# The RWKV key norm on all channels instead of on one value per head and token

## The chip, the cores and the metric

The kernel runs on one core of a Trainium2 chip. The metric is the device time of one execution in microseconds (us). The core has five engines with queues of their own, which run side by side and wait for each other by semaphores: TensorE (PE in the profile; its weight loads are PEld), VectorE (DVE), ScalarE (ACT), GpSimd (POOL) and SyncE (SP), which here only issues the weight DMAs. Matrix products land in PSUM, which has eight banks; everything else lies in SBUF, 128 partitions wide.

## What is computed

The whole program is two transformer blocks over 512 tokens of width 1024. The change lies in the second block's RWKV time mix, in the norm of the key. There are 16 heads of 64 channels, and each head's key vector is divided by its length at every token:

```python
heads = lambda t: t.reshape(B, S, RWKV_HEADS, RWKV_HEAD).astype(f32)
kk = heads(k * k_k)
kk = kk / jnp.maximum(jnp.sqrt(jnp.sum(kk * kk, axis=-1, keepdims=True)), 1e-12)
k = k * (1.0 + (a - 1.0) * k_a)
y = wkv7_scan(r_h, heads(decay), k_h, v_h, -kk, kk * a_h)
```

## The kernel before

The program is written out by hand, one instruction list per engine, in five functions under `nc.Block()`. All PSUM results go through numbered jobs: `job` and `twice` (lines 398 to 405) number them in the order in which PE makes them, `bank_use` gives job j one of the eight banks in turn, `claim` lets PE wait until the bank's last user is read, `fill` marks it full, and `wait_full` and `wait_read` let other engines wait for either. So a job that is taken out of the list shifts the bank of every later one.

The RWKV part is a loop of four passes, q = 0 to 3 (line 1058 for PE, 1672 for ACT, 2323 for DVE, 1926 for POOL). A pass takes four heads, 256 channels, as two tiles (n = 0, 1) of 128 channels by 512 tokens, so two heads share a tile. First PE makes the projections of k, r and v, two tiles each, with `to_channels`: eight steps of three 512-column products per tile. Their weights are split into a high and a low part: ACT copies the high part (`weights_hi`), DVE subtracts it to get the low part (`weights_lo`), both inside `stream_to`, one piece ahead; PE can't begin a projection before the low part of its piece is there (`take_piece`, line 788). Each finished projection is copied out of PSUM by ACT (`to_mix`, two copies) and mixed with the token before by DVE (`mix`, line 2289), through two buffers `z_pad` and `z_c` in turn.

The key norm goes through all engines. ACT squares k times its gain into `t1_q` (lines 1679 and 1683). PE sums the squares by head with `by_head` (line 978): eight products with two columns each leave 16 sums per partition, tokens on the partitions (job "ss"). DVE takes the maximum with 1e-24 (line 2345), ACT the root (1694), DVE the reciprocal (2349), all on a 128x16 tile `kk_stat`. PE spreads the 16 values back over channels and tokens with `spread` (line 986): eight small products for each tile n (jobs "kk"). DVE multiplies k, its gain and the spread factor into `kk_q` (line 2355). From `kk_q` follow, still on DVE, the update of k (2358), `av_q`, the operands `b_h` and `k_h` (2363, 2364, the semaphore "operands_ready"), `a_r`, the bonus product and "operands_ready" again (2373).

Between these steps on DVE's queue stand the group-norm scaling of the pass before (`norm_scale`, 2347, passes 1 to 3), the mix of r1 (2350) and the low part of v1's weights (2351). When `norm_scale` is done, POOL runs two instructions on 128x1024 (`scale_output`, 1919 to 1924), and PE transposes their result between the projections v0 and v1 (`rwkv_out`, 1077). After v1 PE transposes the operands (1080 to 1083) and, when both "operands_ready" are there, starts the small 64-wide products "low" and "gram" (1084 on), behind which the rest of the pass lies as one chain of products.

Of the kernel before, what the change touches and what calls it, by code (L numbers as in the profile page):

```python
# [99 lines left out]
def build_program(nc, d, x_saved, out):  # L100

    with ExitStack() as ctx:
        sems = {}

        def sem(name):
            if name not in sems:
                sems[name] = ctx.enter_context(nc.semaphore(name))
            return sems[name]
# [289 lines left out]
        def job(*key):  # L398
            J[key] = total[0]
            total[0] += 1  # L400

        def twice(q, *kinds):
            for kind in kinds:
                for n in range(2):
                    job(q, kind, n)

        for q in range(4):
            twice(q, "decay", "a")
            if q == 0:
                job(q, "k", 0)  # L410
            job(q, "k", 1)
            job(q, "r", 0)
            job(q, "ss")
            job(q, "r", 1)
            twice(q, "kk")
            job(q, "v", 0)
            if q:
                twice(q - 1, "out")
            job(q, "v", 1)
            twice(q, "tb", "tk", "low")  # L420
            for c in range(TT):
                for x in range(2):
                    job(q, "gram", c, x)
            twice(q, "tv")
            job(q, "bonus")
            for lev, kinds in enumerate((("pa", "pb"), ("pa", "pb", "pd"), ("pa", "pd"))):
                for g in range(2):
                    for kind in kinds:
                        job(q, kind, g, lev)
            for g in range(2):  # L430
                job(q, "pd", g, 3)
                job(q, "x0", g)
            for g in range(2):
                job(q, "mx", g)
                job(q, "mu", g, 0)
            twice(q, "ta")
            for g in range(2):
                job(q, "my", g, 0)
                job(q, "mz", g)
            for g in range(2):  # L440
                job(q, "mu", g, 1)
                job(q, "g", g)
            for g in range(2):
                job(q, "my", g, 1)
            for c in range(TT):
                job(q, "w", c)
            for g in range(2):
                for z in range(2):
                    job(q, "e", g, z)
            twice(q, "s")  # L450
            if q < 3:
                job(q + 1, "k", 0)
            twice(q, "y")
            job(q, "st")
# [305 lines left out]
        def _(pe):  # L760
# [217 lines left out]
            def by_head(j, src):  # L978

                claim(pe, j)  # L980
                for c in range(TT):
                    for n in range(2):
                        ins = mm(ps(j)[:, 4 * c + 2 * n:4 * c + 2 * n + 2], src[:, n, c * P:(c + 1) * P], head_sel)
                fill(j, ins)
# [73 lines left out]
            for q in range(4):  # L1058
# [8 lines left out]
                to_channels(J[q, "k", 1], h_both)  # L1067
                to_channels(J[q, "r", 0], h_both)
                pe.wait_ge(sem("kk_squares"), 2 * (q + 1))
                by_head(J[q, "ss"], t1_q)  # L1070
                to_channels(J[q, "r", 1], h_both)
                pe.wait_ge(sem("kk_scale"), q + 1)
                for n in range(2):
                    spread(J[q, "kk", n], kk_stat, n)
                to_channels(J[q, "v", 0], h_both)
                if q:
                    rwkv_out(q - 1)
# [321 lines left out]
        def _(act):  # L1399
# [272 lines left out]
            for q in range(4):  # L1672
                for kind, dst, bias in (("decay", lw_q, "w0"), ("a", av_q, "a0")):
                    for n in range(2):
                        j = J[q, kind, n]
                        wait_full(act, j)
                        read(j, run(dst[:, n, :], ps(j), ACT.Sigmoid, bias=params(bias, 2 * q + n)))
                act.wait_ge(sem("mixed"), 3 + 6 * q + 1)
                run(t1_q[:, 0, :], k_q[:, 0, :], ACT.Square, scale=params("k_k", 2 * q)).then_inc(sem("kk_squares"), 1)
                mix_of(q, "k", 1)  # L1680
                stream_to(J[q, "r", 0])
                act.wait_ge(sem("mixed"), 3 + 6 * q + 2)
                run(t1_q[:, 1, :], k_q[:, 1, :], ACT.Square, scale=params("k_k", 2 * q + 1)).then_inc(sem("kk_squares"), 1)
                act.wait_ge(sem("decay_sums"), q + 1)
                run(pi_q, b_q, ACT.Exp, bias=stat[:, 33:34], scale=-LOG_DECAY)
                run(pp_q, pp_q, ACT.Exp, bias=stat[:, 32:33], scale=LOG_DECAY)
                run(last_p, b_q.rearrange("p n (c t) -> p (n c) t", t=CHUNK)[:, :, CHUNK - 1], ACT.Exp, scale=LOG_DECAY)
                run(pm_q, b_q, ACT.Exp, bias=stat[:, 32:33], scale=LOG_DECAY).then_inc(sem("decays_ready"), 1)
                mix_of(q, "r", 0)
                stream_to(J[q, "r", 1])  # L1690
                if q:
                    root("gn", q - 1, stat[:, 56:72], stat[:, 56:72])
                wait_read(act, J[q, "ss"])
                run(kk_stat, kk_stat, ACT.Sqrt).then_inc(sem("kk_root"), 1)
                mix_of(q, "r", 1)
                mix_of(q, "v", 0)
                stream_to(J[q, "v", 1])
                if q:
                    rwkv_out(q - 1)
                mix_of(q, "v", 1)  # L1700
                if q:
                    act.wait_ge(sem("gates_ready"), q)
                for kind, dst in (("tb", b_tok), ("tk", k_tok), ("tv", v_tok)):
                    for n in range(2):
                        j = J[q, kind, n]
                        wait_full(act, j)
                        read(j, run(dst[:, :, n * P:(n + 1) * P],
                                    ps(j).rearrange("p (c x) -> p c x", c=TT), ACT.Copy))
                for lev in range(3):
                    for g in range(2):  # L1710
                        to_pair(J[q, "pa", g, lev], g, pw_even if lev == 1 else pw_odd)
                    if lev == 0:
                        stream_to(ra(q + 1, "k") if q < 3 else base["kcvc"])
                for g in range(2):
                    to_heads(J[q, "x0", g], x_a[:, 2 * g:2 * g + 2, :, 0:DH].rearrange("p c h v -> p (c h) v"))
                for g in range(2):
                    to_pair(J[q, "mx", g], g, inv)
                    to_pair(J[q, "mu", g, 0], g, mid)
                for n in range(2):
                    j = J[q, "ta", n]  # L1720
                    wait_full(act, j)
                    read(j, run(x_a[:, :, 2 * n:2 * n + 2, DH:P],
                                ps(j).rearrange("p (c x k) -> p c x k", c=TT, x=2), ACT.Copy))
                phase_loads(act, "ln", L_LN[q])
                for g in range(2):
                    to_pair(J[q, "mu", g, 1], g, mid)
                    copy_out(J[q, "g", g], g_q[:, 2 * g:2 * g + 2, :].rearrange("p c x -> p (c x)"))
                for c in range(3):
                    copy_out(J[q, "w", c], w_a[:, c].rearrange("p h x -> p (h x)"))
                y_out(q)  # L1730
                if q < 3:
                    mix_of(q + 1, "k", 0)
                    stream_to(J[q + 1, "k", 1])
                for x in range(2):
                    wait_read(act, J[q, "y", x])
                run(sq_q, y_q, ACT.Square).then_inc(sem("gn_squared"), 1)
# [230 lines left out]
        def _(dve):  # L1967
# [355 lines left out]
            for q in range(4):  # L2323
# [16 lines left out]
                    norm_sums(q - 1)  # L2340
                mix_of(q, "r", 0)
                stream_to(J[q, "r", 1])
                j = J[q, "ss"]
                wait_full(dve, j)
                read(j, ts(kk_stat, ps(j)[:, 0:16], 1e-24, None, ALU.max))
                if q:
                    norm_scale(q - 1)
                dve.wait_ge(sem("kk_root"), q + 1)
                dve.reciprocal(kk_stat, kk_stat).then_inc(sem("kk_scale"), 1)
                mix_of(q, "r", 1)  # L2350
                stream_to(J[q, "v", 0])
                for n in range(2):
                    j = J[q, "kk", n]
                    wait_full(dve, j)
                    read(j, stt(kk_q[:, n, :], k_q[:, n, :], params("k_k", 2 * q + n), ps(j), ALU.mult, ALU.mult))
                for n in range(2):
                    wait_read(dve, J[q, "kk", n])
                then(stt(k_q, t2_q, 1.0, k_q, ALU.add, ALU.mult))
                then(tt(av_q, kk_q, av_q, ALU.mult))
                dve.wait_ge(sem("decays_ready"), q + 1)  # L2360
# [392 lines left out]
```

## Time and profile before

| | us |
|---|---|
| runs of the kernel before | 1728.4, 1731.57, 1734.35 (median 1731.57) |
| the profiled execution | 1728.88 |
| its span, first to last instruction | 1726.7 |
| share of the chain that ended last | PE 80%, DVE 11% |
| a pass of the RWKV loop, q = 1 (506.90 to 612.28 in the chain) | 105 |

All times in rows count from the start of the span. A row of the order of time has a start, a length, an engine, the line (a helper's line where a helper issues the instruction: 763 is `mm`, 1410 is ACT's `run`, 1989, 1992 and 1996 are `tt`, `stt` and `ts` of DVE), what is written and read, and a count where neighbours are merged; in brackets stands how long the engine was idle before, and who ended the wait.

### The profile page before, as it was taken

Reading aid. Unit: us, or ns where it says so; the run is one execution under the profiler, and the core shown is the slowest. Engines: PE = TensorE matmul, PEld = TensorE weight load, DVE = VectorE, ACT = ScalarE, POOL = GpSimd, SP = SyncE. Lnnn points to the kernel's source line nnn. Section 1 sums busy time; section 2 is a strip of 40 time slices with the busy share of each in tenths; the row PEclk is TensorE's granted clock in tenths of the full one; section 3 lists DMA queues with packets and bytes.
Section 4 is the critical chain, followed back from the end, with each engine's and each line's share of the span. In section 5 each row is a group of like instructions: output and inputs, shape, how many; then the busy total and the mean of one; then the engine's idle time right before and its main releaser. Section 6 shows DMA issues by size and latency. Waiting matters only on the chain.

```text
span 1726.7 us, 34048 instructions
## 1 busy us (share of the span) xinstructions
PE 1632.1 (95%) x14730; PEld 1344.4 (78%) x14730; DVE 891.7 (52%) x1587; ACT 704.2 (41%) x1272; POOL 117.5 (7%) x87
## 2 busy tenths in 40 slices
PE   6899999869999999998999999999999999999998
PEld 5788757758979788796878777778887788888786
DVE  3556334527466483753124687744243777777223
ACT  5443245435253342632323687642223533333222
POOL 0003000001212232132000000000000000000000
PEclk9999969989999999998899999999999999999999
DMA  6222202242011010214212100032342232333131
GB/s 204 74 74 74 97 1 67 81 138 74 10 50 34 27 51 10 59 25 107 50 49 74 50 2 2 13 98 90 97 141 87 86 98 98 98 98 98 61 110 74
DMA packets 110660, 122.11 MB, mean 71 GB/s; under 512 B 21512, under 2 KB 94600, under 8 KB 110384
## 3 DMA queue, kind: packets, MB, share of 16 engines
q1 hardware_dynamic: 102880, 103.72, 19.5%
q10 hardware_dynamic: 7632, 16.22, 2.9%
q8 instruction: 118, 1.93, 0.5%
q14 instruction: 30, 0.25, 0.0%
HBM read 115.73 MB, written 4.19 MB: 69 GB/s over the span
## 4 chain that ended last, share of the span: by engine, by line
PE 80%; DVE 11%; issue 3%; ACT 2%; DMA 2%; ACTq 1%; SPq 0%; DVEq 0%
PE bank L763 77%; PE bank L773 3%; DVE arena L1992 2%; DVE weights_lo L1989 2%; DVE arena L1989 2%; ACT arena L1410 2%; DVE ff_c L1992 1%; DVE act_lo L1989 1%; DVE ff_c L1989 1%; DMA weights<-in_w_in 1%; DMA arena<-in_x 1%; ACTq L644 1%; DVE ff_c L1997 1%; DVE act_t L1989 1%; DMA arena<-in_c_rwkv 1%
## 5 line engine op out<-in xcount | busy, mean ns | idle before, releaser
L1410 ACT ACTIVATE arena<-bank 128x512 f32<-128x512 f32 (+6 forms) x427 | 237.2, 575 | 602.7 <-PE bank L763 569.5
L763 PE MATMUL bank<-h_hi,weights_hi 128*128 128x512 f32 (+1 forms) x1008 | 405.6, 402 | 19.3 <-DVE weights_lo L1989 17.6
L1989 DVE TENSOR_TENSOR weights_lo<-weights,weights_hi 128x1024 fp32r<-128x1024 f32 (+1 forms) x190 | 240.3, 1266 | 318.3 <-ACT weights_hi L1410 306.7
L763 PE MATMUL bank<-arena 64*64 64x64 f32 (+6 forms) x7586 | 384.8, 253 | 20.1 <-issue 10.3
L763 PE MATMUL bank<-h_lo,weights_hi 128*128 128x512 f32 (+1 forms) x1008 | 397.5, 394 | 0.0
L763 PE MATMUL bank<-h_hi,weights_lo 128*128 128x512 f32 (+1 forms) x1008 | 397.1, 394 | 0.0
L763 PEld LDWEIGHTS bank<-arena 64*64 64x64 f32 (+3 forms) x7586 | 310.1, 143 | 71.2 <-issue 57.7
L1410 ACT ACTIVATE weights_hi<-weights 128x1024 fp32r<-128x1024 f32 (+1 forms) x190 | 200.1, 1054 | 191.3 <-PE bank L763 181.8
L763 PEld LDWEIGHTS bank<-h_hi,weights_hi 128*128 128x128 f32 (+1 forms) x1008 | 192.0, 190 | 70.8 <-DVE weights_lo L1989 22.9
L763 PEld LDWEIGHTS bank<-h_hi,weights_lo 128*128 128x128 f32 (+1 forms) x1008 | 191.7, 190 | 41.2
L763 PEld LDWEIGHTS bank<-h_lo,weights_hi 128*128 128x128 f32 (+1 forms) x1008 | 192.3, 191 | 37.8
L1989 DVE TENSOR_TENSOR arena<-bank,arena 128x512 f32<-128x512 f32 (+1 forms) x156 | 83.9, 573 | 64.6 <-ACT arena L1410 44.1
L1410 ACT ACTIVATE arena<-arena,stat 128x128 f32<-128x128 f32 (+4 forms) x172 | 101.4, 595 | 27.1 <-PE bank L763 26.9
L2072 DVE CUSTOM_DVE_ANT_0 arena<-bank,arena 128x128 f32<-128x128 f32 (+3 forms) x160 | 71.8, 488 | 70.2 <-PE bank L763 57.7
L773 PEld LDWEIGHTS bank<-const,arena 128*128 128x128 f32 x552 | 60.7, 142 | 27.6 <-issue 13.2
L773 PE MATMUL bank<-const,arena 128*128 128x128 f32 x552 | 78.4, 281 | 2.1 <-DVE arena L1992 1.6
L763 PE MATMUL bank<-weights_hi,act_hi 128*128 128x512 f32 x176 | 69.9, 397 | 6.2 <-DVE weights_lo L1989 6.2
L1989 DVE TENSOR_TENSOR arena<-arena 128x128 f32<-128x128 f32 (+3 forms) x126 | 70.5, 573 | 6.3 <-ACT arena L1410 3.5
L763 PE MATMUL bank<-weights_hi,act_lo 128*128 128x512 f32 x176 | 69.6, 395 | 0.0
L763 PE MATMUL bank<-weights_lo,act_hi 128*128 128x512 f32 x176 | 69.6, 395 | 0.0
L1992 DVE SCALAR_TENSOR_TENSOR ff_c<-arena,par,ff_c 128x512 f32<-128x512 f32 x88 | 66.2, 752 | 3.1
L1989 DVE TENSOR_TENSOR arena<-arena,bank 128x512 f32<-128x512 f32 x48 | 33.0, 687 | 61.2 <-PE bank L763 60.8
(173 smaller groups left out, 1721.4 us busy)
## 6 DMA issues: line engine op xcount, KB each, us to landing
weights<-in_w_in SPq DMA_DIRECT2D x41, 1024.0 KB, 5.3
weights<-in_ffn_up SPq DMA_DIRECT2D x22, 1024.0 KB, 5.1
weights<-in_ffn_down SPq DMA_DIRECT2D x10, 1024.0 KB, 5.1
weights<-in_w_out SPq DMA_DIRECT2D x8, 1024.0 KB, 5.2
weights<-in_w_in SPq DMA_DIRECT2D x16, 256.0 KB, 4.5
weights<-in_w_branch_rwkv SPq DMA_DIRECT2D x4, 1024.0 KB, 5.3
weights<-in_w_branch_nsa SPq DMA_DIRECT2D x4, 1024.0 KB, 5.2
arena<-in_x SPq DMA_DIRECT2D x4, 512.0 KB, 6.5
```

The lines of the kernel that those rows point to most:

```text
L644: act.dma_start(dst, src).then_inc(sem("loaded_" + name), 16)
L763: return pe.matmul(o, w, x, start=first, stop=last)
L773: ins = pe.transpose(ps(j)[:, i * P:(i + 1) * P], t, ident)
L1410: return act.activation(o, i, f, **kw)
L1989: return dve.tensor_tensor(o, a, b, op)
L1992: return dve.scalar_tensor_tensor(o, a, s, b, op0, op1)
L1997: return dve.tensor_scalar(o, a, s1, s2, op0, op1)
L2072: ins = dve.tensor_tensor_reduce(out=unit(probs, 4 * s + n)[:, 0:w], in0=ps(j)[:, at_:at_ + w], in1=table, scale=1.0, scalar=3.0e38, op0=A ...
```

## The change

The sum by head is made by a product with `head_ones`, the 128x128 matrix that is one where two channels belong to the same head. That leaves in every channel the sum of its head, for all 512 tokens, and needs no way back: root, maximum (now with 1e-12, after the root) and reciprocal are taken on all channels, in `t1_q`, two tiles of 128x512. The job "ss" becomes two jobs; the two jobs "kk", the spread products and PE's wait for the reciprocal go. ACT takes the root straight out of PSUM. On DVE the two products into `kk_q` move ahead of the mix of r1 and of v1's weights.

```diff
@@ -410,9 +410,8 @@
             job(q, "r", 0)
-            job(q, "ss")
+            twice(q, "ss")
             job(q, "r", 1)
-            twice(q, "kk")
             job(q, "v", 0)
@@ -1067,11 +1066,10 @@
                 pe.wait_ge(sem("kk_squares"), 2 * (q + 1))
-                by_head(J[q, "ss"], t1_q)
+                for n in range(2):
+                    claim(pe, J[q, "ss", n])
+                    fill(J[q, "ss", n], mm(ps(J[q, "ss", n]), head_ones, t1_q[:, n, :]))
                 to_channels(J[q, "r", 1], h_both)
-                pe.wait_ge(sem("kk_scale"), q + 1)
-                for n in range(2):
-                    spread(J[q, "kk", n], kk_stat, n)
                 to_channels(J[q, "v", 0], h_both)
@@ -1690,8 +1688,9 @@
                     root("gn", q - 1, stat[:, 56:72], stat[:, 56:72])
-                wait_read(act, J[q, "ss"])
-                run(kk_stat, kk_stat, ACT.Sqrt).then_inc(sem("kk_root"), 1)
+                for n in range(2):
+                    wait_full(act, J[q, "ss", n])
+                    read(J[q, "ss", n], run(t1_q[:, n, :], ps(J[q, "ss", n]), ACT.Sqrt))
                 mix_of(q, "r", 1)
@@ -2340,21 +2339,18 @@
                 stream_to(J[q, "r", 1])
-                j = J[q, "ss"]
-                wait_full(dve, j)
-                read(j, ts(kk_stat, ps(j)[:, 0:16], 1e-24, None, ALU.max))
                 if q:
                     norm_scale(q - 1)
-                dve.wait_ge(sem("kk_root"), q + 1)
-                dve.reciprocal(kk_stat, kk_stat).then_inc(sem("kk_scale"), 1)
+                for n in range(2):
+                    wait_read(dve, J[q, "ss", n])
+                then(ts(t1_q, t1_q, 1e-12, None, ALU.max))
+                then(dve.reciprocal(t1_q, t1_q))
+                for n in range(2):
+                    ins = stt(kk_q[:, n, :], k_q[:, n, :], params("k_k", 2 * q + n), t1_q[:, n, :], ALU.mult, ALU.mult)
+                m = mark(ins)
                 mix_of(q, "r", 1)
                 stream_to(J[q, "v", 0])
-                for n in range(2):
-                    j = J[q, "kk", n]
-                    wait_full(dve, j)
-                    read(j, stt(kk_q[:, n, :], k_q[:, n, :], params("k_k", 2 * q + n), ps(j), ALU.mult, ALU.mult))
-                for n in range(2):
-                    wait_read(dve, J[q, "kk", n])
+                after(m)
                 then(stt(k_q, t2_q, 1.0, k_q, ALU.add, ALU.mult))
                 then(tt(av_q, kk_q, av_q, ALU.mult))
```

## Rows read from the trace of the kernel before

**Rows 1.** The chain in order of time, pass 1: start, length, what.

```profile
506.90 0.69 ACT arena L1410
...
523.91 3.13 PE bank L763 x136
```

**Rows 2.** The same chain in pass 0: the first operand products.

```profile
420.52 4.59 PE bank L763 x192
```

**Rows 3.** Instructions of PE in order of time.

```profile
378.45 3.53 PE L763 MATMUL bank<-arena 64*128 64x512 f32 x8 [5.70 <-issue]
...
498.92 1.84 PE L763 MATMUL bank<-const,arena 128*128 128x2 f32 x16
...
507.64 1.97 PE L763 MATMUL bank<-const,arena 128*64 128x128 f32 x32 [1.33 <-DVE arena L2349]
...
515.91 0.48 PE L763 MATMUL bank<-h_hi,weights_hi 128*128 128x512 f32 x1
...
521.45 1.91 PE L773 MATMUL bank<-const,arena 128*128 128x128 f32 x16
```

**Rows 4.** Instructions of ACT: the root in passes 0 and 1, and two PSUM copies.

```profile
404.93 0.22 ACT L1410 ACTIVATE arena<-arena 128x16 f32<-128x16 f32 x1
...
505.79 0.20 ACT L1410 ACTIVATE arena<-arena 128x16 f32<-128x16 f32 x1
...
517.33 1.08 ACT L1410 ACTIVATE oa_t<-bank 128x512 f32<-128x512 f32 x2
```

**Rows 5.** Instructions of DVE in pass 1.

```profile
506.20 1.22 DVE L1989 TENSOR_TENSOR extra<-extra,stat 128x1024 f32<-128x1024 f32 x1
507.34 0.24 DVE L2349 RECIPROCAL arena<-arena 128x16 f32<-128x16 f32 x1
507.62 2.86 DVE L1992 SCALAR_TENSOR_TENSOR arena<-arena,par 128x512 f32<-128x512 f32 x1
510.40 3.42 DVE L1989 TENSOR_TENSOR weights_lo<-weights,weights_hi 128x1024 fp32r<-128x1024 f32 x1
513.74 1.39 DVE L1992 SCALAR_TENSOR_TENSOR arena<-arena,par,bank 128x512 f32<-128x512 f32 x2
515.25 1.22 DVE L1992 SCALAR_TENSOR_TENSOR arena<-arena 128x1024 f32<-128x1024 f32 x1
```

**Rows 6.** Instructions of DVE in pass 0.

```profile
407.07 0.75 DVE L1992 SCALAR_TENSOR_TENSOR arena<-arena,par 128x512 f32<-128x512 f32 x1 [1.65 <-ACT arena L1410]
...
410.67 1.23 DVE L1992 SCALAR_TENSOR_TENSOR arena<-arena 128x1024 f32<-128x1024 f32 x1
...
417.88 2.07 DVE L1992 SCALAR_TENSOR_TENSOR arena<-arena,par 128x512 f32<-128x512 f32 x3
```

**Rows 7.** Instructions of POOL in pass 1.

```profile
507.57 2.36 POOL L1923 TENSOR_TENSOR extra<-extra,arena 128x1024 f32<-128x1024 f32 x1 [38.15 <-DVE extra L1989]
510.00 2.73 POOL L1924 TENSOR_TENSOR extra<-extra,arena 128x1024 f32<-128x1024 f32 x1
```

**Rows 8.** DVE's groups by form: count, busy us, mean ns of one, idle before.

```profile
L2560 DVE RECIPROCAL stat<-stat 128x4 f32<-128x4 f32 x32 | 5.6, 174 | 0.1
...
L2051 DVE RECIPROCAL stat<-stat 128x1 f32<-128x1 f32 x12 | 1.8, 154 | 0.0
L2306 DVE RECIPROCAL stat<-stat 128x16 f32<-128x16 f32 x4 | 1.0, 253 | 8.9 <-ACT stat L1410 8.9
...
L1996 DVE TENSOR_SCALAR arena<-arena 128x1024 f32<-128x1024 f32 x1 | 0.7, 694 | 0.0
```

**Rows 9.** Two stretches behind idle PE: length, busy by engine, PEclk, DMA share, GB/s.

```profile
55.70:58.00 2.30, 2.30 (x10) 1.89 (x11) 1.60 (x2) 1.55 (x2) 0.00 (x0) 1.00 0.00 0
1601.27:1606.90 5.63, 5.63 (x13) 4.45 (x14) 1.08 (x1) 0.00 (x0) 0.00 (x0) 0.50 0.00 0
```

**Rows 10.** The first PE instruction of these two stretches.

```profile
55.70 0.50 PE L763 MATMUL bank<-h_hi,weights_hi 128*128 128x512 f32 x1 [3.24 <-DVE weights_lo L1989]
...
1601.27 0.79 PE L763 MATMUL bank<-weights_hi,act_hi 128*128 128x512 f32 x1 [3.67 <-DVE weights_lo L1989]
```

## The prediction

> **What bounds the kernel now.** I read the page first: TensorE (PE) makes most of the chain that ended last, VectorE (DVE) little (the shares stand in the table of the profile). A change that only takes work off PE would then pay, and one that lengthens DVE would be hidden; but these are averages, so I went to the chain in order of time around the touched code. The RWKV loop runs four times (passes q = 0 to 3). In pass 1 the chain leaves PE: from 506.90 it runs through ScalarE (ACT) and then DVE, and only at 523.91 returns to PE [rows 1]. Passes 2 and 3 show the same chain 105 and 209 us later. In pass 0 the chain stays on PE, but closely: the matmuls on the operands start at 420.52 [rows 2], and DVE's last operand (two of the three instructions from 417.88, pitch 0.66) is there at 419.2 [rows 6], so DVE has 1.3 us of slack. What a microsecond of DVE costs is therefore about a microsecond in passes 1 to 3, and in pass 0 all but 1.3.
>
> **PE.** Removed: 16 small products per pass that spread the 16 reciprocals, 1.97 us, and the 1.33 us wait in front of them [rows 3]. The eight products that sum the squares by head take 1.84 [rows 3]; in their place stand two 512-column fp32 products. Four such, of 64 rows, took 3.53 [rows 3], so two take 1.76: no change, and projection r1 still ends near 405.7 in pass 0 and 506.3 in pass 1 (where the wait before the spread products begins). Then v0 follows at once, 5.5 us like v1 (515.91 to 521.45) [rows 3]. PE thus gains 3.3 us per pass, but only up to v1, whose weights wait for DVE (below).
>
> **ACT.** The root on 128x16 (0.20 us) becomes two on 128x512 out of PSUM. Two such copies take 1.08 [rows 4]. Its table load stands in front of it before and after. Start 404.93 and 505.79, so the roots are there at 406.0 and 506.9 [rows 4]. Behind them on ACT stands the evacuation of r1, moved by 0.2 in pass 0 (406.1 for 405.86) and by 0.6 in pass 1; DVE wants it only after the reciprocal, so the new wait of ACT (for two sums instead of DVE's maximum) costs nothing.
>
> **DVE, before.** Pass 1: after the group-norm scaling (506.20) the 16-element reciprocal at 507.34, then the mix of r1, 2.86 us, and the low part of v1's weights, 3.42; then the two kk products, and at 515.25 the update of k [rows 5]. The first two are slow: the mix takes 0.75 in pass 0 [rows 6], and an instruction of the low part's shape 1.22 at 506.20 [rows 5]. In pass 1 they lie under two GpSimd (POOL) instructions, 507.57 to 512.73, and end 0.55 and 1.1 us after the one and the other [rows 7]. So 4.3 us of pass 1 is DVE waiting for POOL.
>
> **DVE, after.** The maximum on 128x1024, by an immediate, is 0.694 [rows 8]. The reciprocal of 128x1024 isn't in the trace. One of 1 column takes 154 ns, of 4 columns 174, of 16 columns 253, or 240 at 507.34: 5.5 to 6.6 ns for each further column from 4 to 16, 6.6 from 1 to 16 [rows 5, 8]. From both sides: at the lower end it streams like the 1024 columns at 506.20, 1.22; at the upper, 154 ns + 1023 x 6.7 = 7.0. I take 6.65 (6.35 ns a column), between the slopes, because the step from 4 to 16 columns shows that the cost grows with the width. The two kk products read SBUF instead of PSUM: 1.39 for two now, 0.75 and 0.66 after, no change.
>
> The Trainium skill (VectorE: DVE Perf Modes, Walkthrough: the 8-slice pipeline in each mode) says that the reciprocal is an iterative divide with a repeat count of 8. At its 0.96 GHz that is an estimate of 8.7 us for 1024 columns; the rows' 5.5 to 6.6 ns a column speak for less. By the page four passes would add 8.2 us to the sum.
>
> *Pass 0:* maximum 406.05, reciprocal 406.8 to 413.45, kk products, mix of r1 at 414.8, low part of v1's weights 415.46 to 416.7, update of k at 416.6 where it was 410.67: +5.93. The operands are there at 425.1.
> *Passes 1 to 3:* maximum at 507.34 (the slot of the old reciprocal), reciprocal 508.07 to 514.72, kk products, mix of r1 at 516.08, v1's low part 516.74 to 517.97, update of k at 517.88 where it was 515.25: +2.63. POOL's two instructions now start behind the maximum, at about 508.1, and end near 513, under the reciprocal; the 4.3 us of waiting is what this takes off. It holds only if the reciprocal, which reads one tile, doesn't wait for POOL. No row shows a wide one-input instruction beside POOL. The kk products, with two inputs in SBUF, start after POOL is done.
>
> **What is late next.** v1 can't start before its low part: 416.7 in pass 0 and 518.0 in pass 1. PE is done with v0 at 411.2 and, behind the output transposes (which wait for POOL, 513), at 514.1: it idles 5.5 and 3.9 us. After an idle stretch of 3.67 us the granted clock was 0.50 of full, 1.2 GHz, for 13 matmuls in 5.63 us; after 3.24 us idle it was still 1.00, 2.4 GHz [rows 9, 10]. At the full clock 13 take 3.0 (24 take 5.5), so I add 2.6 to v1, giving 8.15. Bounds: nothing, and 2.6; I take 2.6 because both stretches are longer than the one that fell.
> *Pass 0:* v1 416.7 to 424.9, 1.9 of transposes, the operand matmuls at 426.7 instead of 420.5: +6.2 (at the full clock DVE is last, 425.15: +4.7).
> *Passes 1 to 3:* v1 518.0 to 526.15, transposes to 528.05, instead of 523.91: +4.14 (at the full clock DVE is last, 526.5: +2.6).
> Beyond that the stage is a row of PE work and its own stalls, and I cost it at nothing. The job list loses one PSUM bank use per pass, so banks shift; the claims that change are for banks read over 5 us before. The load of v's next weights is released when v1 ends, some 100 us before they are needed.
>
> **Sum.** 6.2 + 3 x 4.14 = 18.6 us. On the profiled execution, 1728.88 (span 1726.7 and 2.2 around it), that gives 1747.5. It lies in the lower half of the runs shown, whose median is 1731.57 (1728.4 to 1734.35); I take 1748. About 0.3%, 5 us, is what a measurement of this kernel can tell from no change.
>
> **Rivals.**
> *No clock loss.* The idle stretches end before the clock falls, as after 3.24 us [rows 9, 10]. 4.7 + 3 x 2.63 = 12.6: 1742. For it: in passes 1 to 3 PE does transposes between two idle pieces, and 3.9 lies close to the 3.67 that fell. Against: it is longer than that one, and pass 0 idles 5.5.
> *POOL goes first.* POOL starts 0.15 after the scaling ends; DVE's next instruction starts 0.08 before that end [rows 5, 7]. If the roots come 0.4 later than I work out, POOL's first instruction is under way until 509.93 and the maximum waits for it: 2.6 us in three passes, 26.4 in all: 1755. If the reciprocal, too, shares with POOL, POOL's second instruction is pushed behind it and stands in front of the kk products: 5.1 more in three passes instead, 1763. The Trainium skill (SBUF — State Buffer, Who interferes with whom) states that whichever of the two engines starts first holds the shared port pair for the whole instruction, that a tensor_scalar may take it, and that an instruction with one SBUF input outside the 2-port modes doesn't contend. The 2.86 us row agrees with the first; for the reciprocal no run here shows it.
> *The reciprocal is slower than its line*, by a third per column, 8.7 us: 2.05 more in four passes, 26.8: 1756. Against it speak the three widths, none of which lies above 6.7 ns a column. (The repeat count of the Trainium skill, VectorE: DVE Perf Modes, cited above, would give about this.)
> *It streams (the other side: not slower).* If its 0.25 us were mostly a start-up cost and wide ones ran at 1.22 us, DVE would reach the update of k 0.75 later in passes 1 to 3, PE would gain 0.5 in pass 0, and nothing idles long: +1.7, 1731. This decides below about 2.5 us for one reciprocal. Against it stands the step from 4 to 16 columns, 66 to 79 ns, where the maximum does 1024 columns in 694 [rows 5, 8].
>
> **How the numbers follow.** Forecast 0.55; no clock loss 0.15; POOL first 0.13, and with the reciprocal 0.05; slower reciprocal 0.07; streaming 0.05. The forecast's own range is 1743 to 1752. The range reaches to the case without clock loss, less the 2 that a slope of 5.9 ns a column takes off (1740), and to POOL first and the slow reciprocal with 1 to spare (1757); outside lie streaming and the shared reciprocal. Faster by over 0.3%: 0.02; within: 0.05; slower: 0.93.
>
> **What would show it.** In the trace after: four reciprocals of 128x1024 near 6.65 us; the mix of r1 at 0.75 in passes 1 to 3, not 2.86; POOL's two instructions under the reciprocal; a wait of PE for the low part of v1's weights in each pass, 4 to 5.5 us, and matmuls at half clock behind it; the operand matmuls 6 and 4 us later against the start of their pass. The prediction fails if the reciprocal is below 2.5 us, or if POOL delays the maximum or the kk products.

## The result and the profile after

The changed kernel takes 1751.82 us (median of four runs, 1748.41 to 1758.43) against 1730.56 us for the kernel before: a ratio of 1.0125, 95% interval 1.0087 to 1.0163. In two later sets the ratio was 1.0084 (1.0053 to 1.0116) and 1.0106 (1.0078 to 1.0134). The change is a loss of 14 to 21 us, near 18. The profiled execution took 1749.44 us, span 1747.2.

Groups of VectorE by form, after (count, busy us, mean ns of one, idle before): the new reciprocal, and the maximum (one of its five has another use).

```profile
L2347 DVE RECIPROCAL arena<-arena 128x1024 f32<-128x1024 f32 x4 | 26.2, 6553 | 0.1
L1995 DVE TENSOR_SCALAR arena<-arena 128x1024 f32<-128x1024 f32 x5 | 3.5, 691 | 1.3 <-ACT arena L1408 1.2
```

VectorE in pass 0 (first three rows), VectorE in pass 1 (next six) and GpSimd in pass 1, in order of time, after.

```profile
406.01 0.69 DVE L1995 TENSOR_SCALAR arena<-arena 128x1024 f32<-128x1024 f32 x1 [1.25 <-ACT arena L1408]
406.74 6.55 DVE L2347 RECIPROCAL arena<-arena 128x1024 f32<-128x1024 f32 x1
413.33 2.08 DVE L1991 SCALAR_TENSOR_TENSOR arena<-arena,par 128x512 f32<-128x512 f32 x3
...
513.17 1.23 DVE L1988 TENSOR_TENSOR extra<-extra,stat 128x1024 f32<-128x1024 f32 x1
514.31 0.69 DVE L1995 TENSOR_SCALAR arena<-arena 128x1024 f32<-128x1024 f32 x1
515.03 6.55 DVE L2347 RECIPROCAL arena<-arena 128x1024 f32<-128x1024 f32 x1
521.62 2.08 DVE L1991 SCALAR_TENSOR_TENSOR arena<-arena,par 128x512 f32<-128x512 f32 x3
523.62 1.22 DVE L1988 TENSOR_TENSOR weights_lo<-weights,weights_hi 128x1024 fp32r<-128x1024 f32 x1
524.75 1.22 DVE L1991 SCALAR_TENSOR_TENSOR arena<-arena 128x1024 f32<-128x1024 f32 x1
...
514.54 2.72 POOL L1922 TENSOR_TENSOR extra<-extra,arena 128x1024 f32<-128x1024 f32 x1 [38.78 <-DVE extra L1988]
517.34 2.37 POOL L1923 TENSOR_TENSOR extra<-extra,arena 128x1024 f32<-128x1024 f32 x1
```

The reciprocal takes 6.55 us in pass 0, where GpSimd does nothing, and 6.55 in pass 1 with both GpSimd instructions under it. The row of three behind it (two kk products and the mix of r1) takes 2.08 in both passes: the mix no longer waits, where it took 2.86 in [rows 5]. The low part of v1's weights is 1.22 instead of 3.42. Measured from the group-norm scaling, the update of k stands at 11.58 us (524.75 less 513.17) where it stood at 9.05 [rows 5].

TensorE, after: the first matmul of v1 in passes 0 and 1 with the transposes and the next matmul of pass 1, then the four windows of v1 (length, PE busy, granted clock, DMA share, GB/s).

```profile
416.60 0.80 PE L762 MATMUL bank<-h_hi,weights_hi 128*128 128x512 f32 x1 [5.49 <-DVE weights_lo L1988]
...
519.76 1.09 PE L772 MATMUL bank<-const,extra 128*128 128x128 f32 x8 [1.13 <-POOL extra L1923]
524.89 0.80 PE L762 MATMUL bank<-h_hi,weights_hi 128*128 128x512 f32 x1 [4.03 <-DVE weights_lo L1988]
525.48 0.63 PE L762 MATMUL bank<-h_lo,weights_hi 128*128 128x512 f32 x1
```

```profile
416.60:424.89 8.29, 8.29 (x24) 0.64 0.00 0
524.89:532.25 7.36, 7.36 (x26) 0.77 0.01 2
630.89:638.20 7.31, 7.31 (x26) 0.78 0.00 0
742.02:749.97 7.95, 7.95 (x26) 0.70 0.00 0
```

TensorE waits 5.49 us in pass 0, and 1.13 and 4.03 with eight transposes between them in pass 1, and v1 then starts at half clock (0.63 us for the second matmul, where the later ones take 0.40). The chain of pass 1 now runs as follows, where it went through short VectorE steps before [rows 1]:

```profile
515.03 6.56 DVE arena L2347
...
524.89 7.36 PE bank L762 x24
532.25 1.75 PE bank L772 x16
534.00 4.59 PE bank L762 x192
```

One measure is used below: the loop, from the sum-of-squares products of pass 0 to ScalarE's copies of the output that end pass 3. First the two ends before, then after:

```profile
398.37 1.84 PE L763 MATMUL bank<-const,arena 128*128 128x2 f32 x16
...
795.18 1.08 ACT L1410 ACTIVATE extra<-bank 128x512 f32<-128x512 f32 x2 [17.37 <-PE bank L763]
```

```profile
398.33 1.88 PE L762 MATMUL bank<-arena,const 128*128 128x512 f32 x4
...
814.74 1.08 ACT L1408 ACTIVATE extra<-bank 128x512 f32<-128x512 f32 x2 [18.20 <-PE bank L762]
```

That is 396.8 us before and 416.4 after; two more traces of the changed kernel gave 416.5 and 415.7. So 19.6 us of the span's 20.5 lie in the loop, and 0.9 outside it (the step from there to the next matmul takes 18.2 us for 17.1).

### The profile page after: what moved, and what is told of

The parts are those of the page before. It is cut to its first block, busy times and chain, and to the rows that moved or that the text cites. A ratio compares the mean times of both kernels' runs of the same rounds, so it can differ in the third digit from the quotient of the medians.

```text
span 1747.2 us, 33696 instructions
## 1 busy us (share of the span) xinstructions
PE 1636.0 (94%) x14554; PEld 1342.0 (77%) x14554; DVE 905.5 (52%) x1587; ACT 707.5 (40%) x1276; POOL 117.4 (7%) x87
## 4 chain that ended last, share of the span: by engine, by line
PE 76%; DVE 12%; ACT 5%; issue 4%; DMA 2%; ACTq 1%; SPq 0%; DVEq 0%
PE bank L762 72%; PE bank L772 4%; ACT arena L1408 3%; DVE weights_lo L1988 2%; DVE arena L2347 2%; DVE arena L1988 1%; DVE arena L1991 1%; DVE ff_c L1991 1%; ACT L1408 1%; ACT weights_hi L1408 1%; DVE act_lo L1988 1%; DVE ff_c L1988 1%; DMA weights<-in_w_in 1%; ACTq L643 1%; DMA arena<-in_x 1%
## 5 line engine op out<-in xcount | busy, mean ns | idle before, releaser
L1408 ACT ACTIVATE arena<-bank 128x512 f32<-128x512 f32 (+5 forms) x435 | 241.3, 576 | 617.9 <-PE bank L762 586.9
L762 PE MATMUL bank<-h_hi,weights_hi 128*128 128x512 f32 (+1 forms) x1008 | 410.0, 407 | 37.5 <-DVE weights_lo L1988 35.8
L1988 DVE TENSOR_TENSOR weights_lo<-weights,weights_hi 128x1024 fp32r<-128x1024 f32 (+1 forms) x190 | 233.7, 1231 | 317.6 <-ACT weights_hi L1408 306.0
```

Source lines behind the costliest of these rows:

```text
L762: return pe.matmul(o, w, x, start=first, stop=last)
L1408: return act.activation(o, i, f, **kw)
L1988: return dve.tensor_tensor(o, a, b, op)
```

## Experiments

**Is it the width of the reciprocal?** Two kernels leave everything of the change in place but the width. Below is the edit of the first; the second takes `[:, 0, :]`, 512 columns. Both leave the key's norm out: a constant stands in its place.

```diff
-                then(ts(t1_q, t1_q, 1e-12, None, ALU.max))
-                then(dve.reciprocal(t1_q, t1_q))
+                then(ts(t1_q, t1_q, 0.0, 0.05, ALU.mult, ALU.add))
+                then(dve.reciprocal(kk_q[:, 0, 0:16], t1_q[:, 0, 0:16]))
```

> The changed kernel with the wide reciprocal narrowed to 16 columns; everything else of the change (the ones-matrix products, two roots of 128x512, a wide tensor_scalar in the maximum's place, the new order on VectorE) stays. Left out of the computation: the key's norm, which is replaced by the constant 0.05. Theory (the width of the reciprocal is the whole cost): about 0.25 us instead of 6.55 us, so v1's low part comes back to about 413 (relative to a pass 0 that starts as before) and the long idle stretches of PE ahead of v1 go. Pass 0 about -0.5 us against the kernel before. In passes 1 to 3 the kk products, two SBUF inputs each, now meet GpSimd's two instructions and wait some 2 us each; the update of k comes about 0.5 us later than in the kernel before. Sum +1: about 1731 us (1727 to 1736). Rival (the time comes from the rest of the change: the new waits, the shifted PSUM banks, the products with the matrix of ones, the wide roots): it stays near 1750.

Measured: 1731.02 us, ratio 1.0009 (0.9987 to 1.0031). In whole runs the rest of the change, the matrix of ones, the banks, the wide roots and the new waits, costs nothing that can be told; the interval reaches from 2 us less to 5 us more. Where the reciprocal no longer covers GpSimd, the kk products meet it (VectorE, pass 1):

```profile
513.49 5.91 DVE L1991 SCALAR_TENSOR_TENSOR arena<-arena,par 128x512 f32<-128x512 f32 x3
```

The three instructions that take 2.08 behind a wide reciprocal take 5.91 here, under the two instructions of GpSimd, which run from 512.71 to 518.18. The loop of this trace, which is that of the longest of ten runs (1734.98 us), is not as before: 402.6 us, 5.8 more. The operand matmuls come 0.8 us earlier in sum, so 6.6 us lie behind them; what they are is taken up with the filler kernel below.

> The changed kernel with a reciprocal of 512 columns instead of 1024. Left out of the computation: the key's norm, replaced by the constant 0.05. Theory: the reciprocal's cost is per column with nothing large in front, so 3.3 to 3.4 us. In pass 0 PE then idles about 2.2 us ahead of v1, too short to drop the clock, and VectorE is last: about +1.3 us at the operand matmuls against the kernel before. In passes 1 to 3 the reciprocal ends under GpSimd's second instruction and the kk products wait for its end: about +0.8 us each. Sum +3.7: 1734 us (1730 to 1738). Rival (the cost is simply proportional to the width, as it would be without a slack and without the clock): half of the 21 us stays, 1741 us. Rival (a fixed cost of some us per reciprocal): 5 us or more for one, about 1746 us.

Measured: 1736.66 us, ratio 1.0036 (1.0013 to 1.0059), inside the 1730 to 1738 of the theory and under the rivals' 1741 and 1746, though 2.7 above its centre. One reciprocal of 512 columns:

```profile
L2347 DVE RECIPROCAL arena<-arena 128x512 f32<-128x512 f32 x4 | 13.4, 3352 | 0.1
```

6553 less 3352 over 512 columns is 6.25 ns a column, and 3352 less 512 x 6.25 leaves 152 ns: the cost is a straight line, on which the 16 columns of [rows 8] lie too (152 + 100 = 252). In passes 1 to 3 v1 took 8.54, 8.61 and 7.38 us, where 24 matmuls at the full clock take 5.5, behind idle pieces of only 1.12 and 1.92 us; in pass 0, behind 2.29 us, it ran at the full clock. The expectation had no clock loss in this kernel, and its centre was low for that: the operand matmuls come 6.8 us later in sum, where it had 3.7.

**What does the idle TensorE cost?** Matmuls whose result nobody reads fill the wait ahead of v1; the computation stays whole.

```diff
                 if q:
                     rwkv_out(q - 1)
+                claim(pe, J[q, "v", 1])
+                for k in range(16 if q else 23):
+                    mm(ps(J[q, "v", 1]), h_hi[:, k % KT, 0:P], h_hi[:, k % KT, :])
                 to_channels(J[q, "v", 1], h_both)
```

> The changed kernel with matmuls whose result nobody reads (23 in pass 0, 16 in passes 1 to 3, each 128 columns by 512, into v1's own bank, overwritten by v1) in the stretch in which PE otherwise idles ahead of v1. Clock theory: PE keeps the full clock, v1's 24 matmuls take 5.5 us instead of 8.5, 7.4, 7.3 and 8.0. In passes 1 to 3 VectorE's update of k is then last, so only part comes back: pass 0 -1.7, passes 1 to 3 -0.6 to -1.3 each; together -4.4, about 1747 us. Rival (the idle stretch costs nothing by the clock, v1 is slow for another reason): v1 stays above 7 us and the time at 1751 to 1752 or above.

> The kernel with the filler matmuls ahead of v1 once more, beside the changed kernel. If the clock's price is what the prediction put into its sum, four times 2.6 us less what VectorE then holds up (1.7 + 3 x 1.5), it is 6 us faster than the changed kernel, 1742 to 1745 us. If half-clock stretches behind the operand matmuls go as well, 10 to 12 us faster, near 1740 us. If it is no faster, the first comparison was drift: 1747 us or more.

> The changed kernel itself, beside the kernel with the filler matmuls in the same set, as their difference is the price of the clock and the two sets so far put the changed kernel 21 and 14 us above the kernel before. Theory: 1746 to 1752 us. If the half-clock stretch in pass 2, behind PE's own stall among the 64x64 products, belongs to the change, passes 2 is again 3 us or more longer from its operand matmuls to its end than in the kernel with the filler matmuls; if it belongs to one execution, that stretch is equal within 1 us.

Measured: 1739.98 us (ratio 1.006, 1.0036 to 1.0085), and again 1739.24 us (1.0056, 1.0029 to 1.0084) with the changed kernel at 1748.72 in the same set: 9.5 us between the two, more than the 4.4 of the first expectation and a little less than the 10 to 12 that the second gave if half-clock stretches behind the operand matmuls go as well. The windows of v1 with the filler:

```profile
411.62:417.12 5.50, 5.50 (x24) 1.00 0.01 3
517.27:522.80 5.53, 5.53 (x24) 1.00 0.00 0
623.91:629.40 5.49, 5.49 (x24) 1.00 0.00 0
731.24:736.80 5.56, 5.56 (x24) 1.00 0.00 0
```

v1 is back at the full clock in all four passes, and the operand matmuls wait for VectorE instead:

```profile
525.79 1.48 PE L762 MATMUL bank<-arena 64*64 64x64 f32 x74 [1.03 <-DVE arena L1994]
```

From the start of a pass to its operand matmuls (in passes 1 to 3 from the copies that end the pass before), against the kernel before:

| | pass 0 | pass 1 | pass 2 | pass 3 | sum |
|---|---|---|---|---|---|
| changed kernel | +6.4 | +3.1 | +3.1 | +3.7 | 16.3 |
| with filler | +4.6 | +2.5 | +2.5 | +2.5 | 12.2 |

So the clock costs 4.1 us up to there, about what the first expectation said; the two further traces of the changed kernel have sums of 17.0 and 16.2. The whole loop takes 408.1 (from 393.36 to 801.41) and 408.5 us with the filler, 8 us less than in the changed kernel, 11.4 more than before. The other 4 us lie behind the operand matmuls, mostly in pass 2, where the changed kernel had a second half-clock stretch (chain, after):

```profile
644.29 1.26 issue
...
647.02 25.45 PE bank L762 x720
```

The same 720 products take 22.36 us in passes 0 and 1. Of the two further traces of the changed kernel, one had the long form again (25.44), the other the short one (22.36). The kernel with the 16-column reciprocal has the long form in the same pass, without any wide reciprocal:

```profile
640.09 25.45 PE bank L762 x720
```

So the stretch is not shown to come from VectorE's lateness; it comes and goes. The part of the loop behind the operand matmuls differs by more than these 4 us among kernels: 258 us before, 262, 261 and 261 in the changed kernel, 257 and 258 with the filler, and in the kernels of the other experiments 265 (16 columns), 260 (512 columns), 258 (mix first), 262 and 266 (the two with ScalarE's function) and 260 (reordered). With the filler, in both traces, the four windows of 100 us from 400 to 800 stood at 1.00 of the full clock but for one of 0.99. The filler kernel's two profiled executions were at the low end of its runs, so only their loops are compared, not their spans, and some of the 4 us may be the luck of these executions.

**Does the order matter?** The mix of r1 and the low part of v1's weights go back ahead of the maximum.

```diff
+                mix_of(q, "r", 1)
+                stream_to(J[q, "v", 0])
...
-                m = mark(ins)
-                mix_of(q, "r", 1)
-                stream_to(J[q, "v", 0])
-                after(m)
+                then(ins)
```

> The changed kernel with VectorE's mix of r1 and the low part of v1's weights put back ahead of maximum and reciprocal, as in the kernel before. Theory (the reciprocal hides GpSimd's two instructions, which the two-input instructions ahead of it can't): mix 2.9 and low part 3.4 us again in passes 1 to 3, so VectorE's chain is about 3.9 us later per pass; pass 0, where GpSimd has no work there, about -0.2 us. v1 starts early, but PE then idles 8 to 10 us ahead of the operand matmuls and loses up to 3 us per pass by the clock behind it. Together 1763 to 1775 us. Rival (the order doesn't matter, VectorE has the same sum of work): 1751 us or, as v1 starts early, a little less.

Measured: 1758.33 us (ratio 1.0164, 1.0121 to 1.0206), below the 1763 that was the least expected, though the interval reaches to 1766. The interval also overlaps those of the changed kernel; that this kernel is slower rests on its trace. VectorE in pass 1, and what TensorE then does:

```profile
520.65 2.56 DVE L1991 SCALAR_TENSOR_TENSOR arena<-arena,par 128x512 f32<-128x512 f32 x1 [0.53 <-ACT arena L1408]
523.13 3.39 DVE L1988 TENSOR_TENSOR weights_lo<-weights,weights_hi 128x1024 fp32r<-128x1024 f32 x1
```

```profile
540.14 3.34 PE L772 MATMUL bank<-const,arena 128*128 128x128 f32 x16 [7.83 <-DVE arena L1988]
```

The two instructions are slow again, as the theory says, and VectorE's update of k comes 4.7 us later against the sum-of-squares products. But the changed kernel's transposes had been waiting for TensorE (v1 at half clock), and v1 now runs early and at the full clock, so they start only 2.1 us later. Behind the 7.83 us wait they run at half clock, 3.34 us instead of 1.75, and the operand matmuls come 4.1, 4.2 and 3.5 us later than in the changed kernel (0.3 earlier in pass 0). The expectation charged VectorE's delay in full and the clock on top of it; the clock's price had already been paid in v1, and changed its place. Of the 11.5 us more at the operand matmuls, 8.0 are left over the whole loop (424.5), as the part behind them is 258 us long here.

**Can the reciprocal go elsewhere?** Root and reciprocal as one ScalarE function in place in PSUM; no maximum, no reciprocal on VectorE, kk products from PSUM. The lower limit of 1e-12 is left out.

```diff
-                    wait_full(act, J[q, "ss", n])
-                    read(J[q, "ss", n], run(t1_q[:, n, :], ps(J[q, "ss", n]), ACT.Sqrt))
+                    j = J[q, "ss", n]
+                    wait_full(act, j)
+                    run(ps(j), ps(j), ACT.Abs_reciprocal_sqrt).then_inc(sem("kk_scale"), 1)
...
-                then(ts(t1_q, t1_q, 1e-12, None, ALU.max))
-                then(dve.reciprocal(t1_q, t1_q))
```

> The changed kernel with root and reciprocal made by one ScalarE function (reciprocal square root) on 128x512 in place in PSUM; VectorE has neither the maximum nor the reciprocal, and its kk products read PSUM. Left out of the computation: the lower limit of 1e-12 on the norm. Theory (VectorE's length is what counts, and nothing else in the change costs): VectorE's update of k comes 1.4 us earlier than in the kernel before in passes 1 to 3, as the kk products lie under GpSimd's first instruction with one SBUF input each, and PE saves the 16 small products; pass 0 gains 1.8 us. Together -6: about 1724.5 us (1720 to 1729). Rival (the products with the matrix of ones, two banks more and ScalarE's wide functions have their own price): 1731 us or above. Rival (kk products wait for GpSimd all the same): VectorE as in the kernel with the narrow reciprocal, about 1731 us.

Measured: 1730.73 us, ratio 0.9997 (0.9978 to 1.0015): the 1720 to 1729 of the theory was missed, and the number is that of the rivals. At the operand matmuls the gain is there all the same: 37.26 us after the end of the pass before, where it was 38.77, and 20.0 for 22.15 in pass 0, so the kk products don't wait for GpSimd. But ScalarE needs four more table loads (36 for 32), one in each of passes 1 to 3, where it lies on the chain (pass 1 is shown), and one behind the loop, at 807.50:

```profile
508.59 1.28 ACT L1408 ACT_TABLE_LOAD   x1
509.89 0.22 ACT L1408 ACTIVATE stat<-stat 128x16 f32<-128x16 f32 x1
510.12 1.28 ACT L1408 ACT_TABLE_LOAD   x1
511.42 1.07 ACT L1408 ACTIVATE bank<-bank 128x512 f32<-128x512 f32 x2
```

The step from the loop's end to the first matmul behind it took 19.2 us for 17.1. That returns 2.1 of the 6.7 gained. The median shows 1.3 of the 4.6 that would be left, and its interval goes to 3.8. In the trace the rest is lost in the loop, which is 393.4 us, only 3.4 less than before: the part behind the operand matmuls is 3.3 us longer, with stalls of TensorE's own ("issue") of 2.13 us in pass 0 and 2.40 in pass 3, where the loop before has none over 1.6. That they belong to this program is not shown. A rule of the Trainium skill (ScalarE: Activation LUTs, Table sets: the hidden batching unit) asks to batch functions by their table set; the two loads with 0.22 us of work between them are what it warns of, at 1.28 us each here.

In the last kernel the group norm's root takes the same function, and VectorE's 128x16 reciprocal behind it goes:

```diff
-                run(o, i, ACT.Sqrt).then_inc(sem(name + "_root"), 1)
+                run(o, i, ACT.Abs_reciprocal_sqrt).then_inc(sem(name + "_root"), 1)
...
-                then(dve.reciprocal(scale, ms))
-                tt(by_16(y_q), by_16(y_q), along(scale, DH), ALU.mult).then_inc(sem("y_scaled"), 1)
+                tt(by_16(y_q), by_16(y_q), along(ms, DH), ALU.mult).then_inc(sem("y_scaled"), 1)
```

> The kernel with root and reciprocal of the key norm on ScalarE, and now the group norm's root and reciprocal with the same ScalarE function, in place of root (ScalarE) and 128x16 reciprocal (VectorE). Left out of the computation: the lower limit of 1e-12 on the key's norm. Theory (the gain of the ScalarE reciprocal root was given back by the table loads that a further function wants: 32 became 36, one of 1.28 us behind the loop on the path): the table loads go back to 32; in passes 1 to 3 the scaling comes 0.3 us earlier, and with it GpSimd and v1's low part; behind the loop 1.6 us come back. So 2.5 us less than with the ScalarE root alone: about 1728 us, 3 to 4 us below the kernel before. Rival (the loads are not what it was given back to): no difference to the kernel with the ScalarE root alone, 1731 us.

Measured: 1727.63 us, ratio 0.9986 (0.9964 to 1.0009). The loads are 32 again, the operand matmuls come at 36.99 us and the step behind the loop takes 17.7: each part as expected. The total, 1.8 us below the kernel before, can't be told from no change, and the loop of the trace, from the longest of twelve runs (1738.62 us), is 397.2 us: the 7.5 us gained up to the operand matmuls are lost behind them.

**Which VectorE instructions wait for GpSimd?** In the kernel before, the kk products (one input in PSUM) change places with the low part of v1's weights.

```diff
                 mix_of(q, "r", 1)
-                stream_to(J[q, "v", 0])
                 for n in range(2):
                     ... (the kk product of tile n)
+                stream_to(J[q, "v", 0])
```

> The kernel before with one change of order: VectorE's two kk products, which read PSUM, moved ahead of the low part of v1's weights, so that they lie in the time in which the low part would wait for GpSimd. Theory (GpSimd's two instructions hold up only VectorE instructions with two SBUF inputs): the kk products cost nothing there, the low part ends when it did, and the update of k comes 1.3 us earlier in passes 1 to 3; pass 0 about -0.4 at most. Together -4: about 1726.5 us, at the edge of what can be told. Rival (instructions with a PSUM input wait for GpSimd too): no gain, or a loss of up to 2 us per pass: 1731 to 1737 us.

> The changed kernel itself, once more, beside the two below: a second trace of the same program, to tell what repeats from what belongs to one execution. Theory: about 1751 us; the four waits of PE for the low part of v1's weights (5.5 us in pass 0, 1.1 and 4.0 in passes 1 to 3) and the first matmuls of v1 at half clock stand in the same places; from the start of a pass's ACT evacuations of the outputs to the operand matmuls of the next pass again 41.8 us or more where the kernel before has 38.8. Open: whether the second half-clock stretch in pass 2 (behind a 1.26 us stall of PE's own, among the 64x64 products) comes back. If it does in the same place, it belongs to the change and costs some 4 us; if not, it is the lot of one execution.

Measured: 1732.4 us, ratio 1.0006 (0.9983 to 1.0029); the changed kernel beside it 1746.25 us, its waits of 5.49, 1.12 and 4.04 us in the same places. VectorE and GpSimd of the reordered kernel in pass 1:

```profile
515.03 1.39 DVE L1992 SCALAR_TENSOR_TENSOR arena<-arena,par,bank 128x512 f32<-128x512 f32 x2
516.35 2.11 DVE L1989 TENSOR_TENSOR weights_lo<-weights,weights_hi 128x1024 fp32r<-128x1024 f32 x1
...
514.64 2.74 POOL L1924 TENSOR_TENSOR extra<-extra,arena 128x1024 f32<-128x1024 f32 x1
```

The mechanism is right: the two kk products take 1.39 us under GpSimd, as they did alone [rows 5], and the update of k comes 1.5 us earlier against the scaling. The gain is not: before, VectorE came only 0.55 us after TensorE at the operand matmuls (the wait in the line below, of the kernel before), and v1, which waits for nothing in [rows 3], is where it was. So TensorE is last now, and the operand matmuls are only 0.6 us earlier. The forecast of 1726.5 took the 1.3 us in full.

```profile
523.91 3.13 PE L763 MATMUL bank<-arena 64*64 64x64 f32 x136 [0.55 <-DVE arena L1992]
```

## Why the prediction was right

The forecast was 1748 us from a sum of 18.6 us; the three sets gave 14 to 21 more than before, and the loop of the trace 19.6.

- *The reciprocal*: 6.65 us forecast, 6.55 measured. The 66 to 79 ns from 4 to 16 columns [rows 8] were a rate, and it held over a factor of 64 in width. The repeat count of 8 that the Trainium skill gives (VectorE: DVE Perf Modes, Walkthrough: the 8-slice pipeline in each mode), from which the prediction worked out 8.7 us, gives more than these runs show: at the 0.96 GHz that the page gives, 6.25 ns a column would be six cycles, an estimate.
- *GpSimd under the reciprocal*: right, and the 4.3 us of waiting are gone. This is what made a 6.6 us instruction cost 2.5 us of VectorE's chain in passes 1 to 3 (2.63 forecast). The Trainium skill (SBUF — State Buffer, Who interferes with whom) states that a VectorE instruction with at most one SBUF input outside the 2-port modes doesn't contend with GpSimd; the trace agrees with 6.55 us for the reciprocal with and without it, and 1.39 for the kk products that read PSUM.
- *Pass 0*: +6.2 forecast, +6.4 measured; the wait ahead of v1 5.5 forecast, 5.49 measured.
- *Passes 1 to 3*: +4.14 each forecast, +3.1, +3.1 and +3.7 measured. The term that was mis-sized is the clock: 2.6 us for v1 was added in every pass, after the one stretch of [rows 9] with 13 slow matmuls. The waits are as forecast, but v1 took 7.36, 7.31 and 7.95 instead of 8.15, as fewer matmuls ran slow. The size isn't fixed: in the two further traces v1 took between 7.1 and 8.6 us in these passes.
- *"Beyond that ... I cost it at nothing"*: in the trace this part of the loop is 3.3 us longer than before, and 0.9 lie outside the loop. Most of the 3.3 is the second half-clock stretch of 3 us in pass 2, behind a stall of TensorE's own (1.26 us, "issue" in the chain). Whether the zero was wrong stays open: with the filler matmuls that part was 0.9 us shorter than before, but in the kernel with 16 columns, whose reciprocal is as short as before, it was 6.6 us longer.
- So the total was close partly by luck: the terms up to the operand matmuls were 2.3 us too large (1.9 of that the clock), and a rest that stood at zero came out at 4.2 in this trace. Split by the filler kernel, VectorE's lateness costs 12.2 us up to the operand matmuls (12.6 forecast) and the clock 4.1 (6.0 forecast). In whole runs the filler kernel is 9.3 and 9.9 us above the kernel before, and 9.5 below the changed one.

The rivals: without a clock loss the prediction gave 1742, and the filler kernel, which is this case made, takes 1739 to 1740. A streaming reciprocal was to give 1731; the kernel with 16 columns takes 1731.0. The slower reciprocal of 8.7 us falls with the 6.55 measured. GpSimd didn't go first: the maximum began 0.23 us before it (514.31 and 514.54 above), and it was GpSimd's instruction that was longer for it, 2.72 for 2.36 [rows 7].

## What to carry to other kernels

Keep a reciprocal on VectorE narrow: here it cost 6.25 ns for each column per partition, so one value per head and token belongs there and the way back to the channels can be paid in small products. Before an instruction is moved or widened, see which engine is last at the end of its stage; microseconds of VectorE counted in full, in part or not at all here, depending on that. A wait on TensorE should be priced with the slow matmuls behind it, and a filler of unread matmuls measures that price up to the next wait. Where other parts of a loop move by several microseconds from kernel to kernel, a trace shows a gain only up to the next wait; that it reaches the total has to be shown by whole runs.

## What the runs showed of the hardware

The reciprocal is linear in width: 253, 3352 and 6553 ns for 16, 512 and 1024 columns, and takes 6.55 us with GpSimd's two instructions under it as without.

The half clock does not follow from the length of the idle piece alone. In the kernel with the 16-column reciprocal, TensorE waits 1.4 us, does eight transposes and waits 1.26 us in passes 1, 2 and 3 alike; v1 then ran as follows:

```profile
520.59:526.09 5.50, 5.50 (x24) 1.00 0.02 3
624.23:631.50 7.27, 7.27 (x28) 0.81 0.00 0
733.17:740.50 7.33, 7.33 (x27) 0.79 0.00 0
```

The last two windows hold the first transposes behind v1 too; its own 24 matmuls took 7.03 and 7.21 us. Nor does the clock fall only while TensorE idles: in the kernel with 512 columns, pass 3, v1 begins at the full clock behind the same idle pieces as in passes 1 and 2 and drops to half clock after five matmuls (0.40 us for the fifth, 0.63 for the seventh).

Whole runs differ too, and clock and time go together: of 26 executions of the kernel before in one set, the shortest (1717.84 us) had a mean granted clock of 0.981 and the longest (1739.08 us) one of 0.967. Which of the two brings the other is not shown. Gains of a few microseconds, as those of the two ScalarE kernels, are lost in that.
